# Recurrence levels with square and sum products merged, and a later GpSimd series

**Profiler page.** One profiled execution on the slowest core, in us unless ns is written; L12 is line 12 of the kernel. 1 busy time (PEld: TensorE's weight loads), 2 busy tenths in 40 slices (PEclk: granted clock), 3 DMA queues, 4 the chain that ended last, 5 costly groups with the idle time before them and its releaser, 6 DMA issues.

```text
span 766.0 us, 16438 instructions
## 1 busy us (share of the span) xinstructions
PE 664.7 (87%) x7094; PEld 496.2 (65%) x7094; DVE 366.6 (48%) x739; ACT 222.1 (29%) x568; POOL 99.8 (13%) x130
## 2 busy tenths in 40 slices
PE   7999999999975798977899999999983399999923
PEld 6864887888865686867755447765543277777711
DVE  3420129996148779765552231555535722222217
ACT  4250104241433142357322011433311012222214
POOL 0040000000289100000000000000000134343210
PEclk9999999999999699996799999999995599999976
DMA  8833322000220100033023802023669389999635
GB/s 279 327 111 110 111 93 72 1 1 0 64 68 3 58 5 4 3 65 146 28 110 68 328 0 110 28 83 110 220 270 398 128 308 410 408 406 402 256 125 230
DMA packets 43533, 113.91 MB, mean 149 GB/s; under 512 B 10203, under 2 KB 14741, under 8 KB 42156
## 3 DMA queue, kind: packets, MB, share of 16 engines
q1 hardware_dynamic: 38004, 102.18, 36.2%
q0 software_dynamic: 4864, 8.53, 3.1%
q10 hardware_dynamic: 592, 2.13, 0.7%
HBM read 105.88 MB, written 16.24 MB: 159 GB/s over the span
## 4 chain that ended last, share of the span: by engine, by line
PE 74%; DVE 17%; issue 3%; DMA 3%; ACT 2%; SPq 0%; POOL 0%; POOLq 0%; DVEq 0%
PE bank L929 53%; PE bank L1651 8%; PE bank L933 6%; PE bank L1665 4%; PE bank L1637 3%; DVE arena L2300 1%; DVE arena L2120 1%; PE bank L1659 1%; DMA arena<-pair_d 1%; DVE arena L2179 1%; DVE arena L2618 1%; DMA arena<-in_x_prompt 1%; DMA arena<-hn_d,arena 1%; DVE arena L2286 1%; DMA pair_d<-arena 1%
## 5 line engine op out<-in xcount | busy, mean ns | idle before, releaser
L929 PE MATMUL bank<-arena 64*64 64x64 f32 (+13 forms) x5294 | 493.4, 297 | 65.9 <-DMA arena<-pair_d 12.0
L929 PEld LDWEIGHTS bank<-arena 64*64 64x64 f32 (+6 forms) x5294 | 360.1, 159 | 190.1 <-issue 119.6
L1651 PEld LDWEIGHTS bank<-arena 128*64 128x64 f32 x1024 | 58.4, 138 | 19.7 <-issue 19.7
L933 PE MATMUL bank<-arena 128*128 128x128 f32 (+4 forms) x392 | 55.7, 294 | 12.9 <-DMA arena<-in_tables 4.5
L885 POOL DMA_INDIRECT arena<-hn_d,arena x16 | 16.7, 1044 | 376.0 <-DVE arena L2557 354.2
L933 PEld LDWEIGHTS bank<-arena 128*128 128x128 f32 (+4 forms) x392 | 48.6, 161 | 24.1 <-issue 6.6
L1651 PE MATMUL bank<-arena 128*64 128x128 f32 x1024 | 63.4, 276 | 0.0
L2578 DVE TENSOR_TENSOR arena<-bank,arena 128x512 f32<-128x512 f32 x32 | 22.1, 692 | 54.3 <-PE bank L1637 54.3
L1756 ACT COPY arena<-bank 128x260 f32<-128x260 f32 x40 | 14.8, 375 | 101.9 <-PE bank L929 101.9
L889 POOL DMA_INDIRECT pair_d<-arena x32 | 31.8, 993 | 60.2 <-ACT arena L1986 53.2
L1665 PE MATMUL bank<-arena 128*64 128x512 f32 x128 | 34.5, 618 | 0.9 <-ACT arena L1982 0.9
(11 more groups left out here) (260 smaller groups left out, 573.2 us busy)
## 6 DMA issues: line engine op xcount, KB each, us to landing
arena<-in_w_exp_gate SPq DMA_DIRECT2D x32, 512.0 KB, 11.1
arena<-in_w_exp_up SPq DMA_DIRECT2D x32, 512.0 KB, 12.6
arena<-in_w_exp_down SPq DMA_DIRECT2D x32, 512.0 KB, 13.4
arena<-in_w_in SPq DMA_DIRECT2D x4, 2048.0 KB, 8.7
arena<-in_x_prompt SPq DMA_DIRECT2D x8, 512.0 KB, 5.9
arena<-in_w_out SPq DMA_DIRECT2D x2, 2048.0 KB, 8.3
arena<-in_cache_mem_k SPq DMA_DIRECT2D x8, 512.0 KB, 8.2
arena<-in_cache_mem_v SPq DMA_DIRECT2D x8, 512.0 KB, 3.7
```

The lines of the kernel that those rows point to most:

```text
L929: last[0] = pe.matmul(out, lhsT, rhs, start=start, stop=stop, skip_group_check=True)
L933: last[0] = pe.transpose(out, in_, ident[0:n, 0:n])
L1651: ins = pe.matmul(o[BS * g:BS * g + BS, 0:2 * BS].rearrange("p (a f) -> p a f", a=2), rows[:, k, :], w[:, 0:2, lo:lo + BS], start=k == 0, ...
```

**Starting point.**

| what | value |
| --- | --- |
| time, median of 3 runs | 768.24 us (766.04 to 768.33) |
| profiled execution: its own time, its span | 767.87 us, 766.0 us |
| busy share of the span: TensorE, VectorE, ScalarE, GpSimd | 87%, 48%, 29%, 13% |
| identity additions of tile 1 on VectorE: first half (L2300), second half (L2303 x2) | 11.21 us, 0.85 us; the end at 252.62 us |
| TensorE idle before it goes on at 252.68 us, released by L2303 | 8.05 us |
| 230 to 260 us: busy TensorE, VectorE, GpSimd; granted TensorE clock | 18.10, 23.59, 20.16 us; 0.79 |
| 260 to 290 us: busy TensorE, VectorE, GpSimd; granted TensorE clock | 28.09, 23.43, 0.00 us; 0.98 |

**Computes.**

```python
def step(S, inp):
    r_t, w_t, k_t, v_t, a_t, b_t = inp
    sa = jnp.einsum('bhij,bhj->bhi', S, a_t)
    S = S * w_t[:, :, None, :] + sa[..., None] * b_t[:, :, None, :] + v_t[..., None] * k_t[:, :, None, :]
    return S, jnp.einsum('bhij,bhj->bhi', S, r_t)

S_final, y = lax.scan(step, wkv0.astype(F32), seq)
```

**Change tried.** At levels 1 to 3, MM and XM, which have the same stationary matrix N, become one product of 128 moving columns: X and M are read as one strided operand, and the result fills one bank with two halves. ScalarE copies the M half, VectorE adds the X half; in the bank of the first four heads ScalarE goes first, in that of the last four VectorE. VectorE's additions now take the last four heads first. A bank is free when both have read it. The next level's NN waits for ScalarE's copy of the merged product. On GpSimd the second series waits for the identity additions of tile 1 (`s_st` at 4). The diff, cut to its core:

```diff
@@ bank_plan
         if what == "level":
-            if n < 4:
+            if n == 0:
                 g += [(("MM", t, q, n), "a") for q in range(2)]
             if n < 5:
                 g += [(("NN", t, q, n), "a") for q in range(2)]
             if n > 0:
-                g += [(("XM", t, q, n), "v") for q in range(2)]
+                g += [(("XM", t, q, n), "av" if n < 4 else "v") for q in range(2)]
@@ ranks of the evacuations
+    for t in range(TILES):
+        for n in range(1, 4):
+            q0, q1 = ("XM", t, 0, n), ("XM", t, 1, n)
+            rank[q0][1], rank[q1][1] = rank[q1][1], rank[q0][1]
@@ where X, M and the halves of a bank lie
+        def x_at(k, q):
+
+            return at["x"] + (0 if q == 0 else (256, 4640)[(k - 1) % 2])
+
+        def x_half(k, q):
+
+            return slice(256, 512) if x_at(k, q) > at["x"] + 512 * (1 + k % 2) else slice(0, 256)
+
+        def m_half(k, q):
+
+            return slice(0, 256) if x_half(k, q).start else slice(256, 512)
@@ GpSimd
             pool.wait_ge(s_ssa, 1)
+            pool.wait_ge(s_st, 4)
             for p in parts:
                 tt(Stmp[:, p, :], along(1), across(ssa, p), ALU.mult).then_inc(s_pch, 1)
@@ TensorE, level(t, k)
-                def crossed(key, lhs, rhs):
-                    o = [reuse(pe, (key, t, q, k)) for q in range(2)]
+                def crossed(key, lhs, rhs, a=1):
+                    o = [reuse(pe, (key, t, q, k))[:, 0:256 * a].rearrange("p (a n t) -> p a n t", a=a, n=4)
+                         for q in range(2)]
...
-                            mm(o[0][rows, cols], lhs(n)[rows, :], rhs(n)[rows, :])
+                            mm(o[0][rows, :, n, :] if a == 2 else o[0][rows, n, :], lhs(n)[rows, :], rhs(n, rows))
...
+                def X_and_M(h, rows):
+
+                    lo, hi = sorted((x_at(k, h // 4) + h % 4 * CH, at["x"] + 512 * (1 + k % 2) + h * CH))
+                    return arena[rows, lo:lo + 2 * (hi - lo)].rearrange("p (a s) -> p a s", a=2)[:, :, 0:CH]
...
-                if 0 < k < 5:
-                    done(pe, ("MM", t, 1, k - 1))
+                if k == 1:
+                    done(pe, ("MM", t, 1, 0))
+                elif 1 < k < 5:
+                    done(pe, ("XM", t, 1, k - 1), "a")
                 if k > 0:
                     done(pe, ("NN", t, 1, k - 1))
-                if k < 4:
-                    crossed("MM", N, M)
+                if k == 0:
+                    crossed("MM", N, lambda h, rows: M(h)[rows, :])
                 if k < 5:
-                    crossed("NN", M, N)
+                    crossed("NN", M, lambda h, rows: N(h)[rows, :])
                 if k == 1:
                     pe.wait_ge(s_st, 2 * t + 2)
                 elif k > 1:
                     for q in range(2):
-                        done(pe, ("XM", t, q, k - 1))
-                if k > 0:
-                    crossed("XM", N, X)
+                        done(pe, ("XM", t, q, k - 1), "v")
+                if 0 < k < 4:
+                    crossed("XM", N, X_and_M, 2)
+                elif k >= 4:
+                    crossed("XM", N, lambda h, rows: X(h)[rows, :])
@@ ScalarE
-                    for q in range(2 if n < 4 else 0):
+                    for q in range(2 if n == 0 else 0):
                         o = filled(act, ("MM", t, q, n))
...
+                    for q in range(2 if 0 < n < 4 else 0):
+                        o = filled(act, ("XM", t, q, n))
+                        if q == 1:
+                            done(act, ("XM", t, 1, n), "v")
+                        act.copy(Mi[(n + 1) % 2][:, 4 * q:4 * q + 4, :],
+                                 o[:, m_half(n, q)].rearrange("p (h t) -> p h t", h=4)).then_inc(evac["a"], 1)
@@ VectorE
+                    def added(q):
+                        o = filled(dve, ("XM", t, q, n))
+                        if q == 0 and n < 4:
+                            done(dve, ("XM", t, 0, n), "a")
...
+                    if 0 < n < 4:
+                        added(1)
+                        added(0)
+                    elif n > 3:
+                        added(0)
+                        added(1)
```

More of the change, by code:

```diff
@@ L228, in small_kernel @@
     rank, count = {}, {"v": 0, "a": 0}
-    for key, e in plan:
-        count[e] += 1
-        rank[key] = (e, count[e])
+    for key, engines in plan:
+        rank[key] = []
+        for e in engines:
+            count[e] += 1
+            rank[key].append((e, count[e]))
+    for t in range(TILES):
+        for n in range(1, 4):
+            q0, q1 = ("XM", t, 0, n), ("XM", t, 1, n)
+            rank[q0][1], rank[q1][1] = rank[q1][1], rank[q0][1]
     with ExitStack() as ctx:
@@ L563, in reuse @@
             if n >= BANKS:
-                e, k = rank[plan[n - BANKS][0]]
-                pe.wait_ge(evac[e], k)
+                for e, k in rank[plan[n - BANKS][0]]:
+                    pe.wait_ge(evac[e], k)
             return bank(key)
@@ L570, in filled, with done @@
             return bank(key)
-        def done(eng, key):
-            e, k = rank[key]
-            eng.wait_ge(evac[e], k)
+        def done(eng, key, by="av"):
+            for e, k in rank[key]:
+                if e in by:
+                    eng.wait_ge(evac[e], k)
         PARC = {}
@@ L1140, in N @@
                     return N0s[t][:, h, :] if k == 0 else Ni[k % 2][:, h, :]
-                def crossed(key, lhs, rhs):
-                    o = [reuse(pe, (key, t, q, k)) for q in range(2)]
+                def crossed(key, lhs, rhs, a=1):
+                    o = [reuse(pe, (key, t, q, k))[:, 0:256 * a].rearrange("p (a n t) -> p a n t", a=a, n=4)
+                         for q in range(2)]
+                    if a == 1:
+                        o = [b[:, 0] for b in o]
                     for n in range(4):
-                        cols = slice(n * CH, (n + 1) * CH)
                         for u in range(2):
                             rows, other = slice(CH * u, CH * u + CH), slice(CH * (1 - u), CH * (1 - u) + CH)
-                            mm(o[0][rows, cols], lhs(n)[rows, :], rhs(n)[rows, :])
+                            mm(o[0][rows, :, n, :] if a == 2 else o[0][rows, n, :], lhs(n)[rows, :], rhs(n, rows))
                             if n == 3 and u == 1:
                                 close()
-                            mm(o[1][other, cols], lhs(4 + n)[rows, :], rhs(4 + n)[rows, :])
+                            mm(o[1][other, :, n, :] if a == 2 else o[1][other, n, :], lhs(4 + n)[rows, :],
+                               rhs(4 + n, rows))
                     close()
+                def X_and_M(h, rows):
+                    lo, hi = sorted((x_at(k, h // 4) + h % 4 * CH, at["x"] + 512 * (1 + k % 2) + h * CH))
+                    return arena[rows, lo:lo + 2 * (hi - lo)].rearrange("p (a s) -> p a s", a=2)[:, :, 0:CH]
                 def X(h):
@@ L2306, in _ @@
                 elif what == "level":
[L2307 to L2314, removed]
-                        ins.then_inc(evac["v"], 1)
+                    xs = [x_half(n, q) if n < 4 else slice(0, 256) for q in range(2)]
+                    def added(q):
+                        o = filled(dve, ("XM", t, q, n))
+                        if q == 0 and n < 4:
+                            done(dve, ("XM", t, 0, n), "a")
+                        part = o[:, xs[q]].rearrange("p (h t) -> p h t", h=4)
+                        if q == 0:
+                            ins = tt(Xi[:, 0:4, :], Xi[:, 0:4, :], part, ALU.add)
+                        else:
+                            for b in (0, 64):
+                                ins = tt(Xj[n % 2][64 - b:128 - b, :, :], Xj[1 - n % 2][b:b + 64, :, :],
+                                         part[64 - b:128 - b], ALU.add)
+                        ins.then_inc(evac["v"], 1)
+                    if 0 < n < 4:
[4 more added lines that the diff above has]
+                        added(1)
                 elif what == "fin":
```

**After the run.** The kernel now needs 2.3% less time.

The changed kernel takes 749.41 us (median of 4 runs, 748.72 to 750.01), against 767.74 us before; the ratio is 0.9765, with a 95% interval of 0.9745 to 0.9784. That is 18.3 us faster, outside the predicted range. The profiled executions have spans of 766.0 us before and 746.8 us after.

The account below looks back on a forecast made before the run. The prediction took the exchange between TensorE's levels and VectorE's additions to bound the middle of the token recurrence. It summed 768.2 + 3.5 (moved hold) - 0.7 (merge) = 771.0 us, predicting 771 us, range 761 to 777.

Parts of the forecast that it names:

- The hold is lifted: Tile 1 of the token recurrence: the new wait lets the identity addition, held 11.21 us beside GpSimd, go about 10.8 us sooner.
- The hold moves to the query rotation: Rotation's all-SBUF multiply starts near 247, stands 15 us beside GpSimd's later second half; level-2 additions begin about 3.5 us later.
- The merge saves 0.7 us: Recurrence levels: fewer TensorE records, set against the next square's wait and turns in each bank, gain 0.7 us.
- The longer chain costs something: Recurrence levels: the next square waits for the whole merged product, VectorE and ScalarE alternate per bank; no separate size given.
- The term for the products: TensorE, per level: 64 records become 32, 1.3 us becomes 1.1 us, at most 2.4 us saved over 12 levels.
- The way to a faster time that the prediction named: Rotation's instructions pass between GpSimd's, TensorE's 8 us hole vanishes, merge pays 1 to 2 us: 759 us; faster 0.32.

**Why the prediction was wrong.**

The main cause of the 18.3 us is two gains of about the same size. Letting the identity addition of tile 1 run before GpSimd's second series takes a hold of 10.8 us out of the chain: with that wait alone the kernel took 758.62 us instead of 766.24 us. Merging the products takes out another 9 us: with the wait kept and each merged product cut back into two of 64 columns, the kernel took 758.17 us, against 749.41 us for the change. The second gain shows only where the hold is gone: with the merge alone, two runs took 764.47 and 766.31 us, and the one traced, the latter, has the hold.

- **The hold is lifted: right.** The prediction read the 11.21 us of the identity addition as GpSimd shutting out a VectorE instruction with all operands in SBUF, and expected the wait to set it free. It took 0.43 us, the 8 us hole in TensorE vanished, and with it the stretch at 1.2 GHz: between 245 and 280 us the granted clock was 0.80 before and 1.00 after.
- **The hold moves to the query rotation: wrong, the step that decided the sign.** The prediction let the rotation's multiply, the next VectorE instruction with all operands in SBUF behind the state update's, stand 15 us, to the end of the later series, and so made the wait cost 3.5 us. It took 0.50 us; nine all-SBUF instructions that ran beside the series in the kernel after took 0.42 to 0.98 us, some 2.6 us in all over their 0.42 us. The one long hold was taken for a rule. The trace had only it, and a delay of 0.4 us at the very end of another GpSimd stretch, and neither says that every such hold lasts as long as the series. The +3.5 us of this step were in fact -7.6 us for the wait as a whole.
- **The merge saves 0.7 us: mis-sized.** Behind the wait it saves 9 us. The term for the products was of the right order: the prediction allowed at most 2.4 us, and over the recurrence TensorE was busy for 88.74 us with the wait alone and 86.22 us with the merge on top, 2.5 us less (91.05 us with the products cut in two). What was left out is idle time that the profile marks as issue, in which TensorE waits for no engine and no transfer that it shows. Between 215 and 322 us it was 6.4 us before, 10.0 us with the wait alone, 7.1 us with the products cut in two, and 0.5 us with them merged. Cut against merged, the recurrence from the first identity addition to the window's first exponentials took 107.78 us against 96.70 us: 11.1 us, of which 4.8 us are busy time and 6.3 us idle time, which the 6.6 us of issue time account for. Why fewer instructions leave less issue time is not shown.
- **The longer chain costs something: right, and small.** Waiting for the copies of the merged product costs TensorE 3.2 us, which the merge's 9 us already contain.
- **The way to a faster time that the prediction named**, the rotation's instructions getting through between GpSimd's, is what happened, but it priced the merge at 1 to 2 us and so ended at 759 us. That the wait alone took just this time is luck: it has no merge in it.

The wait also does what its short gain does not show. With the merge alone, the same kernel took 747.68 to 751.21 us in three runs and 764.47 and 766.31 us in two, and the trace of the last has the addition held for 12.96 us. The merge alone seems to shift the addition to a moment at which the hold comes and goes (the quick runs were not traced); with the wait the addition ends before the series can begin, and all four runs of the change lie between 748.72 and 750.01 us.

The Trainium skill, "SBUF — State Buffer", section "SBUF: two separate sides", says that a VectorE instruction with two SBUF inputs contends with a GpSimd instruction that reads SBUF, and that the one that starts first gets the shared ports for the whole instruction. The short delays agree: the longest is 0.6 us over the undisturbed 0.42 us, about one GpSimd instruction of the series (5.53 us for eight, 0.69 us each). A hold of 11 to 13 us, across the starts of 16 and more GpSimd instructions, is more than that rule says; why it lasts so long is not shown.

**What to carry to other kernels.**

A VectorE instruction that takes many times its usual time, and ends with a GpSimd series, is worth moving out of that series even if others must run beside it: look at several such instructions before one hold is made a rule. Where a stage is dense in small products that share a stationary matrix, count TensorE's instructions and not only their columns, and look at the issue rows of its waits: idle time there can fall away with the number of instructions. Do not price two changes apart where one leaves a long hold standing: here the merge paid next to nothing beside the hold and 9 us without it. A kernel whose time comes in two groups may be one step from a lucky or an unlucky meeting of two engines, and one wait can fix it to the good one.

**What the runs showed of the hardware.**

What decides whether an all-SBUF VectorE instruction is held for half a microsecond or to the end of a GpSimd series was not found. Coming from idle is not it: with a memset directly ahead the addition was held 11.18 us. An undisturbed start of the series is not enough: a rotation 2.4 us into such a series took 0.79 us. Nor is it enough to be an identity addition: two of 64 rows beside a series' start took 1.18 us for 0.85 us, though the one of 128 rows that was held was never traced beside a series without the hold. What the three long holds (11.18, 11.21 and 12.96 us) share is that they began 7.6 to 9.3 us into a series that no all-SBUF VectorE instruction had met, in its second group of eight. That group alone does not do it either: with the wait alone, a rotation began 0.39 us into it and took 0.62 us, in a series that had met the state update's multiply at its start. How long the series had run undisturbed, and the exact moment of meeting, are left; neither was isolated.

The issue holes are not explained. One of 3.47 us opened at 267.34 us, about 2.5 us after a 1 MB store of the sample states had been issued, and TensorE went on at 270.81 us, near the store's landing (issued at 264.80 us, 5.7 us to landing). The Trainium skill, "Runtime: NRT & Kernel Launch", section "Instruction fetch mechanics", says that each engine's instructions are fetched by DMA in 16 KiB blocks, which is mostly hidden. The profile of the kernel before lists an instruction queue of 57 packets and 0.93 MB, 16 KB each, which agrees with the blocks; that the holes are late blocks is a guess that no run here tests. The store alone does not open such a hole: the kernel after issued the same store at 261.52 us (5.8 us to landing), and its TensorE had no issue hole of more than 0.2 us between 215 and 322 us.
